# A kernel with expert lookup: the query weights handed over tile by tile, in runs of 4 KB per partition

## The chip, the core and the metric

The kernel runs on one core of one Trainium2 chip. The metric is the device time of one execution in microseconds (us), the median of several executions. Engines are named as in the profile: PE is the matrix engine (PEld its weight loads), DVE the vector engine, ACT the scalar engine, POOL the GpSimd engine, SP the sync engine, which here only issues DMAs. Sixteen DMA engines move data between HBM and the on-chip memory, whichever engine issued the transfer.

## What is computed

The reference is one layer of a first block (a state space mixer, a spatial gate and a lookup of experts, PEER) followed by a second block of two layers (a delta rule with windowed attention, full attention, and two MLPs). All is float32. The change concerns the lookup alone, of which this is the core; `xt` is 512 x 1024, `wq` (the input `peer_wq`) is 1024 x 2048, and the tables of the experts have 16,384 rows of 1024 numbers each:

```python
q = (xt @ wq).reshape(t, PEER_HEADS, 2, PEER_HALF)          # 8 heads, 2 halves of 128
sc = jnp.einsum('thkd,hknd->thkn', q, keys)                 # scores against 128 keys per half
s1, i1 = lax.top_k(sc[:, :, 0], 16); s2, i2 = lax.top_k(sc[:, :, 1], 16)
cand = s1[..., :, None] + s2[..., None, :]                  # 256 candidates, the best 16 kept
experts = i1[ia] * 128 + i2[ib]                             # 8 x 16 = 128 rows per token
act = gelu(einsum('td,thkd->thk', x, u_tab[experts])) * softmax(top_s)
y = einsum('thk,thkd->td', act, v_tab[experts])
```

## The kernel before, in words

**Blocks and experts.** The 512 tokens are four blocks of 128. For each block POOL issues 256 indirect DMAs (L655): 128 that fetch, for each token, one row of the table u, and then 128 for the table v. Each brings 128 rows of 4 KB (512 KB) into one slot of a ring of seven (`RING`, L123). A u row is multiplied with the token and summed by DVE (`expert_dot`, L1389), which frees its slot. A v row is scaled by ACT (`scale_row`, L1025), then added into PSUM by eight transposing matmuls on PE (`expert_sum`, L827), which free its slot. POOL waits for the slot of seven transfers earlier (`slot_free`).

**Order of the work.** `first_order` (L160) writes one list, and every engine works through its own parts of it in that order. While the u and v rows of block b go by, the steps of the front part of block b+1 (mixer, gate, queries, choice of experts) are set between them, about one step per row. A front's last part is the queries: head h takes seven steps from step `Q_AT + 7 h`. Beside the v rows of blocks 0, 1 and 2 the queries of blocks 1, 2 and 3 run; only the queries of block 0 have no v rows beside them, but block 0's own u rows.

**The queries.** In `front_tensor`, a head is four parts of eight matmuls (L808), a part per step: parts 0 and 1 multiply weight tile 2h, parts 2 and 3 tile 2h+1 (each tile is 128 query columns of all 1024 rows, 512 KB). Before parts 0 and 2, PE waits until the tile has landed (`d_q`, L806). In the list one row of v (`expert_sum`) follows each step. After the parts ACT copies the query (L1014), PE makes the scores (L817), and DVE chooses the best (L1323 to L1366). A head from the third on also waits until DVE has read the scores of the head two before it (`r_top`, set at L1326).

**The query weights.** The tiles go into two slots in turn (`NQ` = 2, L124). SP issues them in `query_weight` (L602 to L608): the load of tile i waits until the matmuls of tile i-2 are done (`r_q`). All four blocks load the same 16 tiles anew, 64 loads in all. The source is the row-major matrix, with row k*128+p on partition p:

```python
wqv = ap["peer_wq"].rearrange("l (k p) n -> (l p) k n", p=P)
e.dma_start(wqr[:, slot], wqv[:, :, m * P:(m + 1) * P]).then_inc(d_q[slot], 16)
```

So a tile comes as 128 partitions times 8 pieces of 128 numbers, 512 bytes each, 1024 pieces in all; pieces of consecutive rows are 8 KB apart in HBM. Behind these loads SP has nothing to issue for the first block but three loads of `x` after tile 2 and, after all 64, the weights of the tail (L622 on). The weights of the second block are loaded in the same manner, in pieces of 512 bytes (`held_wr`), and the change leaves them as they are.

Of the kernel before, what the change touches and what calls it, by code (L numbers as in the profile page):

```python
# [13 lines left out]
P = 128  # L14
D = 1024
# [211 lines left out]
def build(nc, I, cst1, cst2, out, offs1, offs2):  # L227
    ctx = ExitStack()
    with ctx:
        emit(nc, ctx, I, cst1, cst2, out, offs1, offs2)  # L230


def emit(nc, ctx, I, cst1, cst2, out, offs1, offs2):
    ap = I

    def sem(name):
        return ctx.enter_context(nc.semaphore(name))

    def sbuf(stack, name, shape, dt=F32):
        return stack.enter_context(nc.sbuf_tensor(name, shape, dt))  # L240
# [34 lines left out]
    wqr = sbuf(st, "wqr", [P, NQ, 8, P])  # L275
# [88 lines left out]
    d_q = [sem(f"d_q{i}") for i in range(NQ)]  # L364
# [197 lines left out]

    flat = lambda a: a.rearrange("a b -> (a b)")
    xv = ap["x"].rearrange("o (b p) d -> (o b) p d", p=P)
    wqv = ap["peer_wq"].rearrange("l (k p) n -> (l p) k n", p=P)
    piv = ap["p"].rearrange("l o (b p) d -> (l o b) p d", p=P)
    vec_rows = [
        (0, ap["s5_a_re"].rearrange("l (t g) p -> (l t) (g p)", g=2), 16),
# [33 lines left out]
    def query_weight(e, i):  # L602

        if i < 16 * NB:
            m, slot = i % 16, i % NQ
            if i >= NQ:
                e.wait_ge(r_q, i - NQ + 1)
            e.dma_start(wqr[:, slot], wqv[:, :, m * P:(m + 1) * P]).then_inc(d_q[slot], 16)  # L608

    def first_sync(e):  # L610
        first_loads(e)
        for i in range(16):
            query_weight(e, i)
            if i == NQ:
                e.wait_ge(s_keys, 4)
                for b in range(1, NB):
                    e.dma_start(X[:, b, :], xv[b]).then_inc(d_x, 16)
        for i in range(16, 16 * NB):
            query_weight(e, i)

        e.wait_ge(r_gate, NB)
        e.wait_ge(e_hn, NB)  # L622
        e.dma_start(pg[:, :, :], ap["ple_w_gate"].rearrange("l (k p) n -> (l p) k n", p=P)).then_inc(d_p, 16)
        e.dma_start(pp, ap["ple_w_proj"].rearrange("l (k p) n -> (l p) k n", p=P)).then_inc(d_p, 16)
        e.dma_start(met, ap["meta_tokens_2"]).then_inc(d_p, 16)
        for b in range(3):
            e.dma_start(pin[b], piv[b]).then_inc(d_pin, 16)
        second_loads(e)
        e.wait_ge(t_pT, 1)
        e.dma_start(pin[0], piv[3]).then_inc(d_pin, 16)  # L630
# [2046 lines left out]
```

## Time and profile before

| | us |
|---|---|
| median of 3 executions | 3617.9 |
| lowest and highest | 3612.76, 3623.93 |
| the profiled execution | 3615.73 |
| its span (first to last instruction) | 3613.9 |
| the first block's expert lookup, about | 150 to 1640 of the span |

The span lies 1.8 us below the profiled execution's own time, which is 2.2 us below the median. Over the span PE is busy 74%, DVE 47%, POOL 45%, ACT 35%. A row of the stretches shows, in this order, the stretch in us from the start of the span, its length, the busy time of PE, PEld, DVE, ACT and POOL with the number of instructions, the granted share of PE's clock, the busy share of the 16 DMA engines, and GB/s. A row of waits reads: who waited, for what, us in total, times, longest. A row of a DMA queue has packets, MB, and the time of the packets as a share of 16 engines; q0 is the queue of the indirect DMAs that POOL issues, q1 that of SP's. A row of DMA issues ends with the KB of one and the median us from issue to landing.

### The profile page before, as it was taken

How to read it: one execution, taken by the hardware profiler on the slowest of the kernel's cores; microseconds unless marked ns; L12 is line 12 of the kernel's file. 1: busy time of each engine (PE TensorE's matmuls, PEld its weight loads, DVE VectorE, ACT ScalarE, POOL GpSimd, SP SyncE). 2: the span in 40 equal slices, each digit the busy share in tenths (PEclk: the TensorE clock that was granted, in tenths of full speed). 3: DMA queues.
4: the chain of work that ended last, by engine and by line, in shares of the span. 5: the costliest groups of instructions: out<-in, count | busy, mean ns of one | idle time of the engine just before them, and what ended most of it. 6: DMA issues, size and time to landing. Idle time of an engine off the chain costs nothing.

```text
span 3613.9 us, 43362 instructions
## 1 busy us (share of the span) xinstructions
PE 2660.2 (74%) x17252; PEld 2271.3 (63%) x17252; DVE 1714.1 (47%) x3881; ACT 1272.5 (35%) x1784; POOL 1618.5 (45%) x1389
## 2 busy tenths in 40 slices
PE   5532787319752687227868988887999999889999
PEld 3431577117740577116647877776899998778887
DVE  5599826895579825691026245554310113631010
ACT  2100575107530465017843323333332322433131
POOL 0045554676457654576622222222464633136463
PEclk8665899659976899658989978998899999999999
DMA  5299889999999988999922100000233332013332
GB/s 181 77 345 320 306 317 319 375 401 337 329 356 403 361 316 309 393 400 368 345 85 66 54 1 1 1 1 18 59 90 90 91 88 59 13 47 93 98 92 78
DMA packets 417997, 694.21 MB, mean 192 GB/s; under 512 B 35784, under 2 KB 280691, under 8 KB 417667
## 3 DMA queue, kind: packets, MB, share of 16 engines
q0 software_dynamic: 147456, 536.94, 39.6%
q1 hardware_dynamic: 270339, 154.50, 14.4%
q8 instruction: 136, 2.23, 0.3%
q14 instruction: 66, 0.54, 0.0%
HBM read 689.26 MB, written 2.10 MB: 191 GB/s over the span
## 4 chain that ended last, share of the span: by engine, by line
PE 54%; DVE 17%; DMA 15%; ACT 5%; POOL 4%; issue 4%; SPq 0%; ACTq 0%; DVEq 0%; POOLq 0%
PE PS L1669 27%; PE PS L827 6%; DVE ring L1389 6%; DMA ring<-in_peer_v,eidx 5%; DMA ring<-in_peer_u,eidx 5%; DMA wqr<-in_peer_wq 5%; POOL ring L655 4%; PE PS L808 2%; ACT ring L1025 2%; PE PS L1570 2%; PE PS L1579 1%; PE PS L1576 1%; PE PS L707 1%; PE PS L1691 1%; DVE acc L2481 1%
## 5 line engine op out<-in xcount | busy, mean ns | idle before, releaser
L655 POOL DMA_INDIRECT ring<-in_peer_u,eidx x512 | 482.1, 942 | 451.1 <-DVE act_d L1389 175.8
L1669 PE MATMUL PS<-held_uH,GW 128*128 128x264 f32 (+1 forms) x3008 | 662.4, 315 | 20.2 <-POOL BIG_value L2206 16.1
L655 POOL DMA_INDIRECT ring<-in_peer_v,eidx x512 | 494.5, 966 | 391.9 <-PE PS L827 317.4
L827 PE MATMUL PS<-C,ring 128*128 128x128 f32 x4096 | 544.2, 284 | 145.5 <-ACT ring L1025 144.6
L1025 ACT ACTIVATE ring<-ring,gact 128x1024 f32<-128x1024 f32 x512 | 568.0, 1145 | 182.7 <-DMA ring<-in_peer_v,eidx 167.3
L2192 POOL TENSOR_TENSOR GW<-held_wr,GW 128x1024 fp32r<-128x1024 f32 x178 | 428.7, 2410 | 435.2 <-ACT GW L1961 435.2
L1389 DVE CUSTOM_DVE_ANT_0 ring<-ring,PS 128x1024 f32<-128x1024 f32 x512 | 607.5, 1217 | 31.9 <-DMA ring<-in_peer_u,eidx 22.8
L827 PEld LDWEIGHTS PS<-C,ring 128*128 128x128 f32 x4096 | 473.5, 146 | 212.2 <-ACT ring L1025 192.1
L1669 PEld LDWEIGHTS PS<-held_uH,GW 128*128 128x128 f32 x3008 | 502.8, 193 | 62.6 <-issue 17.4
L1669 PE MATMUL PS<-BIG_value,GW 128*128 128x264 f32 (+1 forms) x1504 | 447.3, 313 | 0.0
L1669 PE MATMUL PS<-hid,GW 128*128 128x264 f32 (+1 forms) x2304 | 366.5, 321 | 0.0
L1669 PEld LDWEIGHTS PS<-hid,GW 128*128 128x128 f32 x2304 | 332.3, 188 | 33.7
L1669 PEld LDWEIGHTS PS<-BIG_value,GW 128*128 128x128 f32 x1504 | 291.0, 193 | 14.9
L1961 ACT CAST GW<-held_wr 128x1024 fp32r<-128x1024 f32 x178 | 185.3, 1043 | 232.0 <-DVE BIG L2432 116.6
L808 PE MATMUL PS<-W,wqr 128*128 128x128 f32 x1024 | 164.0, 317 | 135.3 <-DMA wqr<-in_peer_wq 89.2
L808 PEld LDWEIGHTS PS<-W,wqr 128*128 128x128 f32 x1024 | 150.7, 229 | 141.5 <-DMA wqr<-in_peer_wq 49.5
L2432 DVE TENSOR_TENSOR BIG<-BIG,PS 128x528 f32<-128x528 f32 (+1 forms) x48 | 33.4, 696 | 394.3 <-PE PS L1669 394.3
L2443 DVE TENSOR_TENSOR value<-BIG,PS 128x528 f32<-128x528 f32 (+1 forms) x64 | 44.6, 696 | 316.8 <-ACT BIG L2016 316.8
L668 PE MATMUL PS<-C,W 128*128 128x128 f32 x160 | 32.5, 364 | 217.3 <-ACT W L971 99.5
L668 PEld LDWEIGHTS PS<-C,W 128*128 128x128 f32 x160 | 25.4, 188 | 225.7 <-ACT W L971 100.4
L2206 POOL TENSOR_TENSOR hid<-value,hid 128x528 fp32r<-128x528 f32 (+1 forms) x64 | 84.0, 1312 | 132.8 <-ACT hid L1992 132.8
L731 PE MATMUL PS<-BIG,W 128*128 128x512 f32 x192 | 93.1, 649 | 36.8 <-DVE W L1195 36.8
(465 smaller groups left out, 3481.3 us busy)
## 6 DMA issues: line engine op xcount, KB each, us to landing
held_wr<-in_w_ff SPq DMA_DIRECT2D x128, 512.0 KB, 4.1
wqr<-in_peer_wq SPq DMA_DIRECT2D x64, 512.0 KB, 9.9
held_wr<-in_w_in_ab SPq DMA_DIRECT2D x18, 512.0 KB, 3.8
ring<-in_peer_u,eidx POOLq DMA_INDIRECT x512, 6.7
ring<-in_peer_v,eidx POOLq DMA_INDIRECT x512, 6.4
BIG<-in_w_in SPq DMA_DIRECT2D x4, 1536.0 KB, 11.2
held_wr<-in_w_qkv_c SPq DMA_DIRECT2D x12, 512.0 KB, 3.9
w_out<-in_w_out SPq DMA_DIRECT2D x1, 4096.0 KB, 19.6
```

The costliest lines, as they stand in the source:

```text
L655: e.indirect_dma_start(out=ring[:, i % RING, :], out_offset=None, in_=rows_u if k < HK else rows_v, in_offset=bass.IndirectOffsetOnAxis(ap ...
L668: ins = e.transpose(bk[:, k * P:(k + 1) * P], src[:, (at + k) * P:(at + k + 1) * P], ident)
L731: ins = e.matmul(z_bank[c], xT[:, k, :], w_in[:, k, 512 * c:512 * c + 512], start=(k == 0), stop=(k == 7))
L808: ins = e.matmul(bk[:, half * P:(half + 1) * P], wqr[:, i % NQ, k, :], hnT[:, k, :], start=(k == 0), stop=(k == 7))
L827: ins = e.matmul(bank[6 + j // 4][:, j % 4 * P:(j % 4 + 1) * P], row[:, j * P:(j + 1) * P], ident, start=(k == 0 and j % 4 == 0), stop=(k ...
L1025: e.mul(row, row, gact[:, k:k + 1]).then_inc(*n.up(e_scaled))
L1389: e.tensor_tensor_reduce(row, row, hn, 1.0, 0.0, ALU.mult, ALU.add, act[:, k:k + 1]).then_inc(*n.up(e_dot))
L1570: ins = e.matmul(A[0:c, h * c:(h + 1) * c], MT[:, h], Xi[:, h], start=True, stop=True)
L1669: ins = e.matmul(bank[b + a][:, 0:w], (hi, lo)[w_][:, k * P:(k + 1) * P], (x_hi, x_lo)[x_][:, c0:c0 + w], start=(first and w_ == 0 and x_ ...
L1961: e.copy(r(wH[i % NS]), wr[:, i % NW].rearrange("p k n -> p (k n)")).then_inc(*up(w_hi))
L2192: e.tensor_tensor(r(wL[i % NS]), wr[:, i % NW].rearrange("p k n -> p (k n)"), wH[i % NS], ALU.subtract).then_inc(*up(w_lo))
L2206: e.tensor_tensor(r(dst), value_, hi, ALU.subtract).then_inc(*up(lo_g))
```

## The change

The host hands over `peer_wq` as 16 tiles of 128 partitions by 1024 numbers, in the order in which a tile lies on chip. A load then is 128 pieces of 4 KB, one per partition, which follow each other in HBM. What is loaded, into which slots, when and after which waits stays the same, and so does everything that is computed.

```diff
-    wqv = ap["peer_wq"].rearrange("l (k p) n -> (l p) k n", p=P)
+    wqv = ap["peer_wq"]
...
             if i >= NQ:
                 e.wait_ge(r_q, i - NQ + 1)
-            e.dma_start(wqr[:, slot], wqv[:, :, m * P:(m + 1) * P]).then_inc(d_q[slot], 16)
+            e.dma_start(wqr[:, slot].rearrange("p k n -> p (k n)"), wqv[m]).then_inc(d_q[slot], 16)
...
         a = np.ascontiguousarray(inputs[name])
+        if name == "peer_wq":
+            a = np.ascontiguousarray(a.reshape(8, P, 16, P).transpose(2, 1, 0, 3)).reshape(16, P, D)
         arrays["in_" + name] = a
```

## Rows read from the trace of the kernel before

**Rows 1.** The page's chain that ended last, by line.
```profile
PE PS L1669 27%; PE PS L827 6%; DVE ring L1389 6%; DMA ring<-in_peer_v,eidx 5%; DMA ring<-in_peer_u,eidx 5%; DMA wqr<-in_peer_wq 5%; POOL ring L655 4%; PE PS L808 2%; ACT ring L1025 2%; PE PS L1570 2%; PE PS L1579 1%; PE PS L1576 1%; PE PS L707 1%; PE PS L1691 1%; DVE acc L2481 1%
```
**Rows 2.** Busy time of the engines in six stretches.
```profile
150.00:350.00 200.00, 60.34 (x306) 53.93 (x305) 180.28 (x480) 10.43 (x18) 96.99 (x103) 0.62 0.91 312
508.00:624.00 116.00, 87.94 (x709) 85.41 (x707) 61.33 (x245) 59.99 (x62) 50.00 (x53) 0.90 0.90 312
660.00:790.00 130.00, 33.59 (x78) 16.30 (x79) 125.32 (x222) 7.31 (x11) 94.52 (x101) 0.59 1.02 404
800.00:910.00 110.00, 88.43 (x672) 76.47 (x673) 60.71 (x119) 77.64 (x77) 69.98 (x71) 0.92 0.94 344
913.00:1024.00 111.00, 87.89 (x716) 84.59 (x716) 61.27 (x245) 60.96 (x63) 50.65 (x54) 0.94 0.95 329
1313.00:1430.00 117.00, 87.91 (x710) 85.04 (x709) 61.16 (x245) 60.07 (x63) 50.83 (x53) 0.90 0.89 309
```
**Rows 3.** Waits of PE in the stretches 508:624, 913:1024 and 1313:1430, in that order.
```profile
PE PS L808 <- DMA wqr<-in_peer_wq: 23.6, 4, 7.9
...
PE PS L808 <- DMA wqr<-in_peer_wq: 18.7, 7, 4.8
...
PE PS L808 <- DMA wqr<-in_peer_wq: 24.6, 5, 8.3
```
**Rows 4.** The chain in order of time, two pieces in 508:640: start, us, what.
```profile
514.67 16.04 DMA wqr<-in_peer_wq
530.75 2.08 PE PS L808 x8
```
**Rows 5.** PE in order of time, in 508:532: start, us, instructions, idle time before.
```profile
508.28 1.06 PE L808 MATMUL PS<-W,wqr 128*128 128x128 f32 x8
...
519.27 1.09 PE L808 MATMUL PS<-W,wqr 128*128 128x128 f32 x8
...
521.97 1.04 PE L827 MATMUL PS<-C,ring 128*128 128x128 f32 x8
```
**Rows 6.** DMA queues in the stretch 514.67:530.75.
```profile
q0 software_dynamic: 1216, 4.40, 71.0%
q1 hardware_dynamic: 2994, 1.51, 33.1%
```
**Rows 7.** Waits of SP's own queue, whole span.
```profile
SPq L608 <- PE PS L808: 1337.7, 61, 292.5
```
**Rows 8.** DMA queues in the stretch 2500:2900, where only SP's queue runs.
```profile
q1 hardware_dynamic: 63356, 31.94, 27.6%
```
**Rows 9.** DMA queues in the stretch 660:790, where only POOL's queue runs.
```profile
q0 software_dynamic: 14395, 52.43, 101.8%
```
**Rows 10.** DMA issues, whole span.
```profile
held_wr<-in_w_ff SPq DMA_DIRECT2D x128, 512.0 KB, 4.1
wqr<-in_peer_wq SPq DMA_DIRECT2D x64, 512.0 KB, 9.9
...
w_out<-in_ple_w_gate SPq DMA_DIRECT2D x1, 4096.0 KB, 21.1
```
**Rows 11.** DMA queues in the stretch 1440:1475: gathers beside loads in longer pieces.
```profile
q0 software_dynamic: 2161, 7.85, 58.0%
q1 hardware_dynamic: 1803, 6.26, 45.3%
```
**Rows 12.** DMA issues in the stretches 508:624, 913:1024 and 1313:1430, in that order.
```profile
wqr<-in_peer_wq SPq DMA_DIRECT2D x16, 512.0 KB, 10.6
...
wqr<-in_peer_wq SPq DMA_DIRECT2D x16, 512.0 KB, 9.6
...
wqr<-in_peer_wq SPq DMA_DIRECT2D x14, 512.0 KB, 9.2
```
**Rows 13.** Waits of PE in the stretch 150:345, the queries of block 0.
```profile
PE PS L808 <- DVE W L1326: 45.4, 4, 15.8
PE PS L808 <- DMA wqr<-in_peer_wq: 22.3, 6, 8.1
```

## The prediction

> **What bounds the kernel now.** I began with the chain of waits that ended last. In its list by line, the query weights themselves stand out: 5% of 3614 us, some 180 us, in which the chain is a weight load in flight [rows 1]. That share is no gain: a chain that is led back through a load would, without it, run through something else. So I went on to the table of stretches [rows 2]. It holds the queries of block 0 (150 to 350), those of blocks 1 to 3 beside v rows (508 to 624, 913 to 1024, 1313 to 1430), a stretch of u rows (660 to 790) and one of v rows without queries (800 to 910). The three query stretches are 116, 111 and 117 us long, 344 us together; no engine fills them (PE 88 us of each), and the DMA engines are 0.89 to 0.95 busy at 309 to 329 GB/s, where the u rows reach 404. Block 0 is another matter: DVE is busy 180 of 200 us.
>
> Third, the waits. In the three stretches PE stands 23.6, 18.7 and 24.6 us for query weights, 66.9 us in 16 waits [rows 3]. Fourth, one of them in order of time: the chain enters a load at 514.67 and leaves it at 530.75, when PE takes up L808 [rows 4]. PE had run out of work after the row of 521.97 [rows 5], so it needed the tile about 8 us after its issue and got it after 16. As PE works in order, the v rows behind it stand too, their slots are not freed, and the gathers stop. Last, why is it so late? In those 16 us SP's queue moved 1.51 MB in 2994 packets, the gathers' queue 4.40 MB in 1216 [rows 6]. The engines were full; the weights got about 2.5 times as many turns as the gathers, but a quarter of the bytes, because each of their pieces is an eighth as long. SP is not the cause: it waits 1337.7 us for PE, in 61 waits, to free a slot [rows 7].
>
> **What the change does, part by part.** Added and removed on the compute engines: nothing. The number, order and waits of the instructions stay, SP's included; nothing is queued differently behind a wait. The host's rearrangement is outside the device time.
>
> *The engines' time for a load.* Where SP's queue runs alone in pieces of 512 bytes, 31.94 MB take 27.6% of 400 us: 289 GB/s, 28 ns for a piece on its engine [rows 8]. Gathers in pieces of 4 KB take 101.8% of 130 us for 52.43 MB: 396 GB/s, 165 ns [rows 9]. A load of 0.524 MB goes from 1.81 to 1.32 us, 0.49 us less. The three stretches hold 16, 16 and 14 loads [rows 12], 46 in all: 22.5 us of DMA time less.
>
> The Trainium skill, page "DMA: Bandwidth & Descriptors", section Specifications, has 512 bytes as the least transfer that runs at line rate; by it this term would be 0 instead of 22.5 us. The two rates above do not bear it out, so the sum goes by the rows.
>
> *The landing.* The trace has loads in 4 KB pieces beside gathers at 1440 to 1475: there SP's queue gets 6.26 MB and the gathers 7.85 MB [rows 11], near half each, and a load of 4096 KB lands after 21.1 us [rows 10], 2.6 us per 512 KB. A load of 512 KB beside no gathers lands after 4.1 us, of which 1.81 are its bytes, so 2.3 us are fixed [rows 8, 10]. A tile then lands after 2.3 + 2.6, about 5 us, instead of 9.9 at the median; one that has another before it, a few us apart, after 6 to 7. That is below the 8 us at which PE needs it, so nearly all 16 waits go.
>
> *What that is worth.* A wait that goes saves its length only if gathers keep up, so I bound the three stretches (344 us; 53, 54 and 53 gathers [rows 2], 46 loads) from both sides.
> - PE alone: 344 - 66.9 = 277 us.
> - DMA filled as beside the u rows: 130 us for 101 gathers, 1.287 us per 512 KB [rows 2]; 206 such units are 265 us, 79 less than now. No gain can be larger.
> - The pace of the v rows without queries: 110 us for 71 gathers, 1.55 us [rows 2]; 206 units are 319 us, 25 less. There other steps of the front hold up PE and ACT, which a query stretch has less of: between the waits a head takes 519.27 - 508.28 = 11.0 us on PE [rows 5], and its nine units at 1.287 us are 11.6.
> - DMA busy now: 0.90 x 116 + 0.95 x 111 + 0.89 x 117 = 314 us; less 22.5 it is 291.5, a saving of 52 if the engines then stand full.
>
> I take 289 us, a saving of **55**, near the last value, because it comes from the same stretches. PE's clock gives a little cover: it is granted 0.90 to 0.94 of full speed in these stretches [rows 2], and the first eight L808 after the wait take 2.08 us on the chain [rows 4] against 1.06 as executed before it [rows 5]; without waits PE would not fall back, but DMA is then the bound, so I count nothing. Late next, after the weights, are the gathers: ACT for a v row.
>
> *Block 0.* PE waits there too, 22.3 us for weights, but 45.4 for DVE [rows 13], and DVE is the engine that fills the stretch [rows 2]. Worth 0; its cover is DVE's row of dots and choices. Without that cover the 22.3 us would be the most to gain; the most to lose is priced below as the rival that ends slower. *The first two tiles* are loaded in the setup, ahead of block 0's stretch: 0. *The tail and second block*: untouched, they move forward as a whole.
>
> **Sum.** 55 us off the profiled execution's 3615.7 is 3560.7; the median stands 2.2 us higher, so 3563, or 1.5% less.
>
> **Rivals.**
> 1. *The ring takes over.* Seven slots and a chain of gather, scaling and transposes hold the pace to that of the v rows, 1.55 us. Gain 25, time about 3593. For it: DMA is only 0.94 busy at 800 to 910 [rows 2], with no weights in it. Against: the 11.0 us head of PE.
> 2. *The tile lands no sooner.* If an engine's turn is not one piece but a run of them, some 4 KB from either queue, the weights have their share already and longer pieces change nothing but 22.5 us of engine time, which PE's waits leave idle. Gain about 0, time 3618. Against: in rows 6 bytes stand 1 to 2.9, in rows 11 1 to 1.25; turns of equal bytes would give about the same in both. The Trainium skill, same page, section "Queues, rings and completion order", says that an engine takes turns between queues by packets of some 9 to 17 descriptors; by that rule this rival would hold. The packet counts of rows 6 speak rather for turns of single pieces.
> 3. *Slower: the gathers pay.* A load's piece holds an engine 165 instead of 28 ns [rows 8, 9]. A gather has eight pieces per engine (512 KB over 16 engines in pieces of 4 KB), so beside a load it lands up to 8 x 137 ns = 1.1 us later. Place: block 0, where DVE takes gathers in order and no weight wait is on the path to give anything back: 14 loads, 15 us. In the three stretches 46 loads cost 51 us and give back the waits, half of them (33) if tiles still come late: 15 + 51 - 33 = 33 us slower, 3651. It decides from the point where no landed row is in store when a load starts. Against: bytes and total engine time fall, and DVE's 0.90 in block 0 [rows 2] says that rows are usually there.
> 4. *More than forecast*: all DMA idling goes, and block 0 gives some: 3538 or less.
>
> **How the numbers follow.** Forecast 0.62 (gain 40 to 78), the ring 0.20, no sooner 0.09, gathers pay 0.05, more 0.04. The predicted time is the forecast's. The range runs from 3540 (the bound of 79) to 3598, just beyond the ring's 25; it leaves out the last three cases, 0.18. A measurement of this kernel tells about 0.3%, 11 us, from no change. Faster by over that: forecast, ring and more, 0.86, and a little of the second: 0.87. Same: 0.08. Slower: 0.05.
>
> **What would show it.** Right: the waits of PE for weights in the three stretches fall from 66.9 us to under 15; median landing of a tile is 5 to 7 us; SP's queue shows 8 times fewer packets for the tiles; each stretch is 93 to 100 us long with DMA over 0.95 busy; block 0 keeps its length within 5 us; u stretches and everything after 1640 keep theirs. Wrong: landings near 10 us (rival 2); waits gone but ACT waiting for v gathers in their place and stretches above 105 us (rival 1); block 0 longer by 10 us with DVE waiting for u gathers (rival 3).

## The result, and the profile after

The changed kernel takes 3533.7 us (median of 9 executions, 3524.9 to 3546.1), the one before, measured beside it, 3613.1 (10 executions): a ratio of 0.978, 95% interval 0.976 to 0.980, or 79 us less. The forecast was 55 less and 3563 us; the way was right, the size too small, and the time lies 6 us below the range. The profiled execution of the changed kernel took 3534.8 us, its span is 3533.0, 80.9 below the span before.

The table of stretches of the changed kernel, with the three query stretches, each from the first L808 of its block to the last (columns as ahead of the prediction):

```profile
508.00:596.00 88.00, 80.67 (x699) 76.65 (x697) 61.48 (x245) 61.38 (x60) 50.23 (x53) 1.00 1.02 402
885.00:975.00 90.00, 81.70 (x706) 77.52 (x705) 61.69 (x244) 61.67 (x61) 50.20 (x53) 1.00 1.01 396
1264.00:1352.00 88.00, 81.03 (x703) 77.20 (x702) 60.16 (x242) 61.83 (x61) 49.79 (x53) 1.00 1.01 397
```

They were 116, 111 and 117 us long [rows 2] and are 88, 90 and 88: 344 against 266 us with the same 53 gathers or one less, 78 of the 81 us (the windows are cut to whole us; between the exact starts of the first and the last L808 it is 340.5 against 265.8, 75 us). The DMA engines, 0.89 to 0.95 busy before, stand full, at the rate of the u rows. PE's clock is granted at 1.00 of full speed, the upper of its two levels, where it was 0.90 to 0.94 [rows 2]; for nearly the same instructions its busy time fell from 88 to 81 us a stretch.

The waits of the first of these stretches, longest first:

```profile
POOL ring L655 <- PE PS L827: 35.9, 49, 1.3
DVE tk L1323 <- PE PS L817: 29.8, 7, 16.8
ACT ring L1025 <- DMA ring<-in_peer_v,eidx: 15.3, 22, 1.3
PEld PS L827 <- ACT ring L1025: 11.1, 17, 1.3
ACT W L1014 <- PE PS L808: 8.9, 7, 2.1
PE PS L827 <- ACT ring L1025: 7.0, 13, 1.1
```

No wait for weights is among them; in all three stretches PE has none left, where it had 66.9 us [rows 3]. POOL's longest wait for PE to free a slot is 1.3 us here. ACT now waits somewhat more for v gathers, 22 times and never longer than 1.3 us; before, that row read:

```profile
ACT ring L1025 <- DMA ring<-in_peer_v,eidx: 11.3, 15, 1.7
```

PE in order of time, at the place where it had run dry at 523 and stood for 7.8 us until 530.75 [rows 4, 5], goes straight on (start, us, instructions; the first line is the first L808 of the stretch):

```profile
507.75 1.06 PE L808 MATMUL PS<-W,wqr 128*128 128x128 f32 x8
...
521.39 1.04 PE L827 MATMUL PS<-C,ring 128*128 128x128 f32 x8
522.27 1.06 PE L808 MATMUL PS<-W,wqr 128*128 128x128 f32 x8
```

The DMA queues of the same stretch, and the issues over the whole span:

```profile
q0 software_dynamic: 7654, 27.86, 80.7%
q1 hardware_dynamic: 2038, 7.43, 21.1%
```
```profile
wqr<-in_peer_wq SPq DMA_DIRECT2D x64, 512.0 KB, 7.0
```

SP's queue moves 7.43 MB in 21.1% of 88 us, 400 GB/s, where pieces of 512 bytes ran at 289 [rows 8]. A tile lands after 7.0 us at the median, before 9.9 [rows 10]. The chain's list by line no longer has the weights; gathers of v have gone from 5% [rows 1] to 9%:

```profile
PE PS L1669 27%; DMA ring<-in_peer_v,eidx 9%; DVE ring L1389 7%; PE PS L827 6%; DMA ring<-in_peer_u,eidx 4%; POOL ring L655 4%; ACT ring L1025 2%; PE PS L1570 2%; PE PS L1579 1%; PE PS L1576 1%; PE PS L707 1%; PE PS L808 1%; PE PS L1691 1%; DVE acc L2481 1%; PE PS L1868 1%
```

Block 0 kept its length: the stretch after it begins at 507.75 us, before at 508.28 [rows 5], and DVE kept its 180 us. PE's wait for weights there went from 22.3 to 7.2 us, and its wait for DVE rose from 45.4 [rows 13] to 63.1 in exchange:

```profile
150.00:350.00 200.00, 58.06 (x307) 52.66 (x308) 180.15 (x481) 10.42 (x18) 96.71 (x103) 0.61 0.87 311
```
```profile
PE PS L808 <- DVE W L1326: 63.1, 5, 15.7
...
PE PS L808 <- DMA wqr<-in_peer_wq: 7.2, 3, 4.0
```

### The profile page after: what moved, and what is told of

Its sections match the earlier page's. It is cut to its first block, busy times and chain, and to the rows that moved or that the text cites. A ratio compares the mean times of both kernels' runs of the same rounds, so it can differ in the third digit from the quotient of the medians.

```text
span 3533.0 us, 43362 instructions
## 1 busy us (share of the span) xinstructions
PE 2630.9 (74%) x17252; PEld 2240.9 (63%) x17252; DVE 1716.7 (49%) x3881; ACT 1280.3 (36%) x1784; POOL 1618.4 (46%) x1389
## 3 DMA queue, kind: packets, MB, share of 16 engines
q1 hardware_dynamic: 212995, 154.50, 13.8%
## 4 chain that ended last, share of the span: by engine, by line
PE 53%; DVE 19%; DMA 14%; ACT 6%; POOL 4%; issue 4%; SPq 0%; ACTq 0%; DVEq 0%; POOLq 0%
PE PS L1669 27%; DMA ring<-in_peer_v,eidx 9%; DVE ring L1389 7%; PE PS L827 6%; DMA ring<-in_peer_u,eidx 4%; POOL ring L655 4%; ACT ring L1025 2%; PE PS L1570 2%; PE PS L1579 1%; PE PS L1576 1%; PE PS L707 1%; PE PS L808 1%; PE PS L1691 1%; DVE acc L2481 1%; PE PS L1868 1%
## 5 line engine op out<-in xcount | busy, mean ns | idle before, releaser
L827 PE MATMUL PS<-C,ring 128*128 128x128 f32 x4096 | 535.9, 280 | 154.9 <-ACT ring L1025 152.5
L1025 ACT ACTIVATE ring<-ring,gact 128x1024 f32<-128x1024 f32 x512 | 576.3, 1147 | 200.5 <-DMA ring<-in_peer_v,eidx 179.3
L827 PEld LDWEIGHTS PS<-C,ring 128*128 128x128 f32 x4096 | 458.0, 143 | 230.2 <-ACT ring L1025 210.1
L808 PE MATMUL PS<-W,wqr 128*128 128x128 f32 x1024 | 147.4, 297 | 70.9 <-DVE W L1326 63.1
L808 PEld LDWEIGHTS PS<-W,wqr 128*128 128x128 f32 x1024 | 137.2, 212 | 73.0 <-DVE W L1326 64.1
```

Source lines behind the costliest of these rows:

```text
L808: ins = e.matmul(bk[:, half * P:(half + 1) * P], wqr[:, i % NQ, k, :], hnT[:, k, :], start=(k == 0), stop=(k == 7))
L827: ins = e.matmul(bank[6 + j // 4][:, j % 4 * P:(j % 4 + 1) * P], row[:, j * P:(j + 1) * P], ident, start=(k == 0 and j % 4 == 0), stop=(k ...
L1025: e.mul(row, row, gact[:, k:k + 1]).then_inc(*n.up(e_scaled))
```

## The experiments

Three theories were open ("before" beside a run is the kernel before, measured with it). A: the length of the pieces sets the weights' share of turns, so when a tile lands, so PE's waits; behind them the stretches run at the full rate of the DMA engines. B: it is the place in HBM, pieces 8 KB apart against a tile in one run. C: it is the engines' own time for a load, by whatever way it falls.

**Place against length, 1.** The changed kernel's tiles, each in one run of 512 KB, but read in pieces of 512 bytes.

```diff
-            e.dma_start(wqr[:, slot].rearrange("p k n -> p (k n)"), wqv[m]).then_inc(d_q[slot], 16)
+            e.dma_start(wqr[:, slot].rearrange("p (c k) n -> p c (k n)", c=8), wqv[m].rearrange("c p n -> p c n")).then_inc(d_q[slot], 16)
...
-            a = np.ascontiguousarray(a.reshape(8, P, 16, P).transpose(2, 1, 0, 3)).reshape(16, P, D)
+            a = a.reshape(8, P, 16, P).transpose(2, 1, 0, 3).reshape(16, P, 8, D // 8)
+            a = np.ascontiguousarray(a.transpose(0, 2, 1, 3))
```

> The tile lies together in HBM (512 KB in one piece) as in the changed kernel, but is read in pieces of 512 bytes. Theory A (the length of the pieces sets the weights' share of turns beside the gathers, and so when a tile lands): median landing 9 to 10 us, PE waits some 67 us for weights in the three query stretches, time as before, 3613. Theory B (the place in HBM counts, pieces 8 KB apart against a tile in one run): landing 7 us, no waits, 3534 as the changed kernel.

Measured: ratio to before 1.000 (0.998 to 1.003). Its three query stretches, and PE's waits for weights in them:

```profile
508.00:628.00 120.00, 88.95 (x704) 85.70 (x703) 61.19 (x245) 59.75 (x61) 50.05 (x53) 0.89 0.88 308
915.00:1027.00 112.00, 87.93 (x706) 84.91 (x704) 61.05 (x245) 60.18 (x61) 49.89 (x54) 0.91 0.93 324
1317.00:1437.00 120.00, 88.52 (x704) 85.29 (x703) 61.09 (x245) 60.14 (x61) 49.63 (x54) 0.89 0.87 302
```
```profile
PE PS L808 <- DMA wqr<-in_peer_wq: 26.8, 7, 7.6
...
PE PS L808 <- DMA wqr<-in_peer_wq: 19.6, 5, 8.1
...
PE PS L808 <- DMA wqr<-in_peer_wq: 27.0, 5, 7.3
```

73.4 us of waits and a landing of 9.0 us, near those of before. The stretches are 352 us together instead of 344, in a profiled execution that was the slowest of the run's ten (3630.3); by the medians the place in HBM is worth nothing that can be told.

**Place against length, 2.** Pieces of 4 KB, 64 KB apart: a partition holds its runs of all 16 tiles.

```diff
-            e.dma_start(wqr[:, slot].rearrange("p k n -> p (k n)"), wqv[m]).then_inc(d_q[slot], 16)
+            e.dma_start(wqr[:, slot].rearrange("p k n -> p (k n)"), wqv[:, m]).then_inc(d_q[slot], 16)
...
-            a = np.ascontiguousarray(a.reshape(8, P, 16, P).transpose(2, 1, 0, 3)).reshape(16, P, D)
+            a = np.ascontiguousarray(a.reshape(8, P, 16, P).transpose(1, 2, 0, 3)).reshape(P, 16, D)
```

> Pieces of 4 KB, but those of neighbouring partitions 64 KB apart in HBM. Theory A: as the changed kernel, 3534, landing 7 us, no waits for weights in the three stretches. Theory B: as before, 3613, with landings near 10 us.

Measured: 0.977 (0.973 to 0.982), 3530.8 us, the changed kernel's time. PE waits 1.7 us for weights in the three stretches together, and a tile lands after 7.1 us:

```profile
wqr<-in_peer_wq SPq DMA_DIRECT2D x64, 512.0 KB, 7.1
```

B has fallen from both sides.

**Pieces between.** The first edit with `c=4` (1 KB) and `c=2` (2 KB).

> Tile in one run, read in pieces of 1 KB. Theory A: half the turns of 512-byte pieces, median landing about 8 us, waits for weights of 5 to 30 us in place of 67, time 3545 to 3570. Theory B: 3534. Theory C (only the engines' own time for a piece counts, by however it falls from 1.81 to 1.32 us a load): between 3613 and 3534 in step with the load's engine time, and waits that shrink only in that step.

> Tile in one run, read in pieces of 2 KB. Theory A: a tile lands inside the 8 us that PE leaves it, waits under 10 us, time 3532 to 3545. Theory B: 3534. Theory C: some 3550, since the engine time of a load is not yet at its least.

Measured: 1 KB 0.990 (0.985 to 0.995), 3579.2 us; 2 KB 0.981 (0.976 to 0.985), 3538.8 us. PE's waits for weights in the three stretches, 1 KB first, then 2 KB:

```profile
PE PS L808 <- DMA wqr<-in_peer_wq: 12.1, 6, 3.3
...
PE PS L808 <- DMA wqr<-in_peer_wq: 15.1, 7, 3.5
...
PE PS L808 <- DMA wqr<-in_peer_wq: 12.8, 6, 3.9
```
```profile
PE PS L808 <- DMA wqr<-in_peer_wq: 3.9, 5, 2.0
...
PE PS L808 <- DMA wqr<-in_peer_wq: 1.4, 2, 0.8
...
PE PS L808 <- DMA wqr<-in_peer_wq: 2.9, 3, 1.4
```

At 512 bytes, 1, 2 and 4 KB the waits are 73, 40, 8 and 0 us. This does not yet tell A from C. At 1 KB SP's queue, with 7.87 MB in 22.4% of 102 us (its row is not shown), runs at 344 GB/s, 1.52 us a load; that is 60% of the way from 1.81 to 1.32. The time has gone 45% of the way (from the 3616.2 us of before beside it to 3579.2, with 3533.7 as the end), but the interval of the run reaches from 24% to 66%; and C's 3550 for 2 KB lies within that run's interval. The next run decides. The expectation of A for 1 KB was too low as well, by 9 us: I had it wait 30 us at most, and it waits 40. The medians of the landing (9.0, 8.8, 8.3, 7.0 us) hardly show the difference; at 2 KB most waits are gone though the median is above the 8 us that PE leaves. That the late ones among the loads make the waits is likely, but not shown.

**Early instead of quick.** The kernel before with four slots, so that each load is issued two tiles earlier; the pieces stay at 512 bytes.

```diff
-NQ = 2
+NQ = 4
...
-    lng = sbuf(st, "lng", [P, 512])
-    lnb = sbuf(st, "lnb", [P, 512])
-    gffn = sbuf(st, "gffn", [P, D])
...
-        e.tensor_tensor(vn, vn, lng[:, :], ALU.mult).then_inc(*up(dve))
+        e.tensor_tensor(vn, vn, glu_w[:, 0, :], ALU.mult).then_inc(*up(dve))
...
-        e.tensor_tensor(vn, vn, lnb[:, :], ALU.add).then_inc(*up(f_vn))
+        e.tensor_tensor(vn, vn, glu_w[:, 1, :], ALU.add).then_inc(*up(f_vn))
...
-        e.scalar_tensor_tensor(hs, Xb, sm[:, 5:6], gffn[:, :], ALU.mult, ALU.mult).then_inc(*up(r_hs))
+        e.scalar_tensor_tensor(hs, Xb, sm[:, 5:6], w_out[:, 0, :], ALU.mult, ALU.mult).then_inc(*up(r_hs))
```

The lines that drop the three vectors' loads and merge semaphores are left out here. With other factors in the norms the kernel computes other values and fetches other rows of the tables, in the same number.

> The kernel before with four slots for query tiles instead of two, so that a load is issued two tiles earlier; row-major matrix and pieces of 512 bytes as before. For the room three vectors that scale or shift (the lookup's norm gain, the gate's norm gain and shift) are replaced by rows of other weights, and two semaphores are merged with others in the setup. Theory A (lateness first, engine time second): the waits for weights in the three stretches go, 67 us to under 10, and the stretches run at the DMA engines' full rate with the long loads, 53 x 1.287 + 15 x 1.81 = 95 to 97 us each: 3560 or so, 50 us less than before. Theory C (engine time alone): no gain, 3613. If all of the gain were the landing: 3534.

Measured: 0.989 (0.986 to 0.991), 3563.1 us. Its stretches, and the DMA queues of the first:

```profile
508.00:602.00 94.00, 82.26 (x706) 79.01 (x704) 61.71 (x245) 61.06 (x62) 50.23 (x53) 0.98 1.05 375
889.00:988.00 99.00, 83.66 (x711) 80.95 (x710) 61.41 (x245) 61.15 (x63) 50.70 (x54) 0.97 1.02 363
1276.00:1373.00 97.00, 83.67 (x708) 80.74 (x707) 60.40 (x243) 60.63 (x63) 50.69 (x53) 0.96 1.00 354
```
```profile
q0 software_dynamic: 7650, 27.84, 77.3%
q1 hardware_dynamic: 14382, 7.26, 27.6%
```

290 us in place of 344, with the engines full and not one byte or piece of the tiles less. C, which expected no gain, is out as the only cause. The run also divides the gain of the changed kernel: **in the stretches 54 of its 78 us come without shorter loads, from the engines no longer running dry, and 24 (290 to 266) with them.** The medians divide it more evenly: 45 us from the kernel before, 3608.3 beside this run, to ahead_512 (32 to 52 by the interval), and 37 from there to the next run, ahead_4k, which differs from this one by the pieces alone. The stretches are read from one execution of each kernel, so the first part is known only as somewhere from two fifths to about two thirds. The waits did not go as expected: PE still stands 26.5 us for weights (6.1, 11.2 and 9.2), since tiles queued four deep land after 17 us. With the engines at a share of 1.00 to 1.05 the transfers go on during such a wait.

**Early and quick.** The changed kernel with the same four slots and replacements.

> The changed kernel with four slots, with the same replacements as ahead_512. Theory A: nothing is left to wait for, 3534 within 10. If waits for weights still cost something in the changed kernel (the landing of 7 us against 8): up to 15 us less.

Measured: 0.977 (0.975 to 0.979), 3525.9 us; the interval covers the changed kernel's ratio. No wait for weights is left anywhere, and the stretches are 87, 88 and 87 us. More slots give nothing that can be told.

**No loads.** The tiles are loaded for block 0 only.

```diff
-        if i < 16 * NB:
+        if i < 16:
...
-                if part % 2 == 0:
+                if part % 2 == 0 and blk == 0:
```

> The changed kernel with the query tiles loaded for block 0 only; blocks 1 to 3 multiply whatever two tiles lie in the slots. That leaves out 48 of 64 loads. Theory A (the three stretches are now bound by the DMA engines, with PE right behind at 11.0 us a head): they fall from 88 to 83 us each, in all 15 to 20 us, 3515 to 3520. If the ring of gathers bounds them and the loads are hidden: 3534. If DMA were the bound with nothing behind it: 61 us less, 3473.

Measured: 0.976 (0.973 to 0.979), 3517.8 us, about 16 below the changed kernel. Its first query stretch, and its gathers' queue there:

```profile
508.00:592.00 84.00, 79.55 (x711) 77.89 (x710) 60.66 (x243) 59.51 (x63) 50.84 (x53) 1.00 0.93 337
```
```profile
q0 software_dynamic: 7747, 28.21, 92.8%
```

The stretches, from the first L808 to the last, are 83.3 us in all three blocks: 53 rows at PE's 11.0 us for seven [rows 5] are 83.3. So the DMA engines bind the changed kernel here, and PE stands 5 us behind them, or the ring: at the 1.55 us of a v row without queries [rows 2] it would take 82 us for 53, too near to tell the two apart; 48 loads fewer bring a quarter of their 63 us (48 at 1.32).

**The same edit where nobody waits.** The 128 tiles of the second block's MLPs handed over in the same way.

```diff
-            e.dma_start(wr[:, slot], src).then_inc(d_f[slot], 16)
+            whole = len(src.shape) == 2
+            e.dma_start(wr[:, slot].rearrange("p k n -> p (k n)") if whole else wr[:, slot], src).then_inc(d_f[slot], 16)
...
+        if name == "w_ff1_2":
+            a = np.ascontiguousarray(a.reshape(2, 8, P, 32, P).transpose(0, 3, 2, 1, 4)).reshape(2, 32, P, D)
+        if name == "w_ff2_2":
+            a = np.ascontiguousarray(a.reshape(2, 4, 8, P, 8, P).transpose(0, 1, 4, 3, 2, 5)).reshape(2, 4, 8, P, D)
```

> The changed kernel with the 128 tiles of the second block's MLP weights handed over in the same way, 4 KB per partition, instead of 512 bytes. No engine waits for these loads and nothing runs beside them. Theory A: 3534 within 8, although 63 us of DMA engine time go and the landing falls from 4.1 to about 3.6 us. Theory C: up to 63 us less.

Measured: 0.979 (0.977 to 0.982), 3533.4 us, the changed kernel's time. Its loads, and SP's queue over the whole span, of the changed kernel and of this one:

```profile
held_wr<-in_w_ff SPq DMA_DIRECT2D x128, 512.0 KB, 3.4
```
```profile
q1 hardware_dynamic: 212995, 154.50, 13.8%
...
q1 hardware_dynamic: 98307, 154.50, 13.2%
```

The loads land sooner, 3.4 us against 4.1 [rows 10], and it is worth nothing: engine time that no one waited for had no price here. The expectation's 63 us of engine time did not go, though: 13.8% of 3533.0 us against 13.2% of 3528.5 is some 22 us, 0.17 a load. Beside the gathers the same edit saved more: over the three query stretches SP's queue was busy 77.5 us before and 56.3 after (rows in the next section), 21 us for 46 loads, 0.46 each.

## Why the prediction was right, and where it was wrong

The measured 3533.7 us lie below the range. The way in which the change works was forecast rightly; what failed is the price of the filled stretches, the fourth point.

- **What bounds the kernel**: right. The gain lies in the three query stretches (78 of 81 us), and block 0, the u rows and the second block kept their lengths: from the last L808 of one query stretch to the first of the next it is 290 and 290 us before, 289 and 290 after, and from the last of all to the end 2185 and 2181.
- **The engines' time for a load**: right for loads beside gathers. The two rates, 289 and 396 GB/s, gave 22.5 us; SP's queue runs at 400 after, its busy time in the stretches fell by 21, and the step from ahead_512 to the changed kernel is 24 in the stretches. The Trainium skill has 512 bytes as the least transfer at line rate ("DMA: Bandwidth & Descriptors", Specifications). The measured 289, 344 (1 KB) and 400 GB/s (4 KB) on one queue contradict it. The 396 is not the rate of 4 KB pieces everywhere: where nothing runs beside them, ff_4k gained a third of what this pair of rates gives.
- **The landing**: right in what it decides, off in size. I had 5 us, 6 to 7 for the second of two; it is 7.0 at the median, still below 8, and all waits in the three stretches went.
- **What that is worth**: here it failed, in the term "DMA busy now: 314 us; less 22.5 it is 291.5", next to which I set my 289. I took 314 us of busy time as work that stays but for the loads. Measured, it fell to 1.02 x 88 + 1.01 x 90 + 1.01 x 88 = 270 us. The loads' part fell by 21 us, as the term has it; the gathers' part, which it left as it was, fell by 21 as well, from 234 to 213, as the two groups of rows below this list show: about 7 for 2.6 MB less in the shorter stretches, about 14 because a gather's pieces took less time. The gathers of the u stretch, at 396 GB/s, had shown it before [rows 9]. The run ahead_512 puts a number to the error: filling the engines alone brings the stretches to 290, which is what I had forecast for filling and shorter loads together; the shorter loads come on top, to 266. The bound of the same list that prices gathers and loads at the rate of the u rows, 265 us, was the value itself. I had it as the limit that no gain passes, and it was reached.
- **PE's clock**: "so I count nothing" left the list's first bound too high. "PE alone: 344 - 66.9 = 277" keeps PE at the 0.90 to 0.94 that it was granted in these stretches; the measured 266 is 11 below it. At 1.00 PE's busy time in the three stretches went from 264 to 243 us, and in no_reload PE is through with them after 3 x 83.3 = 250 us. By the bound as it stood, the 265 of the DMA engines was out of reach.
- **The range**: it ended at that bound, 79 below a median of 3617.9. The median of ten executions of the kernel before is 4.8 lower, so that a gain of 79 falls outside. The bound was met; the edge of a range should have left room for the median under it.
- **Rivals**: the ring taking over is refuted for these stretches by the DMA share of 1.01 to 1.02 and by their length, 266 us where its pace gives 319. A tile that lands no sooner is refuted by the waits, and by the series from 512 bytes to 4 KB; with it go turns of equal bytes. The Trainium skill has turns by packets of some 9 to 17 descriptors ("DMA: Bandwidth & Descriptors", Queues, rings and completion order). No run here shows how long a turn is: between equal numbers of pieces and equal bytes, rows 6 (2.5 to 1 in pieces, 1 to 2.9 in bytes) lie in the middle, so that the prediction's "turns of single pieces" is not shown either. The gathers did pay, as rival 3 says: ACT's waits for them in the first stretch went from 11.3 to 15.3 us, but block 0 did not grow.
- **What would show it**: waits under 15 us (0), landing 5 to 7 (7.0), block 0 within 5 us, DMA over 0.95: all as said, except the length, 88 to 90 in place of 93 to 100.

The two queues in the three stretches, of the kernel before:

```profile
q0 software_dynamic: 7836, 28.52, 67.1%
q1 hardware_dynamic: 14904, 7.52, 22.2%
...
q0 software_dynamic: 7880, 28.67, 70.3%
q1 hardware_dynamic: 15272, 7.71, 23.9%
...
q0 software_dynamic: 7900, 28.74, 67.0%
q1 hardware_dynamic: 14560, 7.34, 21.6%
```

and of the changed kernel:

```profile
q0 software_dynamic: 7654, 27.86, 80.7%
q1 hardware_dynamic: 2038, 7.43, 21.1%
...
q0 software_dynamic: 7696, 28.02, 79.9%
q1 hardware_dynamic: 2054, 7.50, 20.9%
...
q0 software_dynamic: 7541, 27.45, 79.5%
q1 hardware_dynamic: 2016, 7.34, 21.5%
```

Before, for the gathers that is 0.671 x 116 + 0.703 x 111 + 0.670 x 117 = 234 us for 85.9 MB, 367 GB/s; after, 0.807 x 88 + 0.799 x 90 + 0.795 x 88 = 213 us for 83.3 MB, 391 GB/s. PE's waits for weights alone do not make the low rate: in the first of these stretches no_reload has no such wait and no load beside the gathers, but its engines are not full (0.93), and 28.21 MB take 92.8% of 84 us, 362 GB/s. In ahead_512, with full engines beside pieces of 512 bytes, the first stretch has 27.84 MB in 77.3% of 94 us, 383 GB/s. So in these kernels the busy time of engines that were not full overstated the work in them. Why a piece then takes longer stays open.

## What to carry to other kernels

A load that shares the DMA engines with transfers in longer pieces can come late in short pieces, however few its bytes, as here, and whoever waits for it in order holds up everything behind. Lengthen the pieces (2 KB got nearly all of it here) or issue earlier, but only where somebody waits; the same edit on loads that nobody waited for brought nothing. To price a stretch whose engines run dry, multiply all its transfers by the rate of a stretch that is full, and do not carry over the busy time of the broken one.

## What had not been expected of the hardware

The gathers' own pieces took less engine time once the engines stood full: 391 GB/s of busy time against 367, and 362 in no_reload, where no load runs beside them. Longer pieces saved 0.46 us of engine time for a load beside gathers and 0.17 for a load alone. And where a tile lies in HBM, in one run or in pieces 64 KB apart, could not be told from the time: 3533.7 and 3530.8 us with pieces of 4 KB; with pieces of 512 bytes the tile in one run took 1.000 of the time of the row-major matrix.
